# One layer of a hybrid decoder on 8 cores: one group of softmax exponentials and three row steps of the feed-forward blocks change their place in the instruction order

### What does this kernel compute?

```
u = rms_norm(h, attn_norm)
gq, gk, gv, gg, ga, sq, sk, sv = split_cols(u @ w_in)
o_gla = gla_group(gq, gk, gv, gg, ga, ...)
o_swa = swa_sink_group(sq, sk, sv, sinks, positions)   # softmax over [scores, sink]
h = h + concat(o_gla, o_swa) @ w_out
h = h + conv_ffn(rms_norm(h, ffn_norm), ...)
return rms_norm(h, final_norm)

def conv_ffn(x, w_gate, w_up, conv_w, conv_b, w_down):
    gte = x @ w_gate                                   # (512, 5632)
    conv = conv_b + sum over 3 taps of conv_w[tap] * gte shifted
    h = silu(conv) * (x @ w_up)
    return h @ w_down
```

### What was edited?

It has two parts. `swa_exp(0, 1)` and `swa_sink(0)`, the second group of the first softmax, move from step 154 to step 151 of ScalarE's order (`S_EXP`). In the blocks, `gate_columns`, `hidden` and `hidden_lo` of VectorE keep their slot but go from behind the splits of that step to ahead of them; `hidden_hi` of ScalarE goes from the first step of slot 2, ahead of the splits, to the first step of slot 1, behind the splits. No instruction is added or removed, and no wait is changed.

```
-S_MAX, S_EXP = ((136, 141), (169, 171)), ((142, 154), (171, 172))
+S_MAX, S_EXP = ((136, 141), (169, 171)), ((142, 151), (171, 172))
...
@@ ScalarE's loop, ahead of the splits
-                if j == 2 and c == 0 and kind == "up":
-                    hidden_hi(b)
@@ ScalarE's loop, behind the splits
                 _, j, (kind, b) = ffn_at(w)
+                if j == 1 and kind == "up":
+                    hidden_hi(b)
                 if j == 2 and kind == "gate":
                     conv_start(b)
@@ VectorE's loop, ahead of the splits
+            if w >= W_FFN + 4 and c == 0:
+                _, j, (kind, b) = ffn_at(w)
+                if kind == "gate" and j == 1:
+                    gate_columns(b)
+                if kind == "up" and j == 1:
+                    hidden(b)
+                if kind == "up" and j == 2:
+                    hidden_lo(b)
             for q in splits_at(s):
                 split_lo(q)
@@ VectorE's loop, behind the splits
             if w >= W_FFN + 4 and c == 0:
                 _, j, (kind, b) = ffn_at(w)
-                if kind == "gate" and j == 1:
-                    gate_columns(b)
                 if kind == "gate" and j == 3:
                     conv_taps(b)
-                if kind == "up" and j == 1:
-                    hidden(b)
-                if kind == "up" and j == 2:
-                    hidden_lo(b)
```

### What did one profiled run look like?

The page is one execution under the profiler, slowest core; times in us unless marked ns, Lnnn a source line. Parts: engine busy times, 40 slices in busy tenths (PEclk is TensorE's granted clock), DMA queues, the critical chain, the costliest instruction groups (busy, mean ns, idle before and its releaser), DMA issues.

```text
span 665.0 us, 6555 instructions; the slowest of 8 cores (659.9 to 665.0 us)
## 1 busy us (share of the span) xinstructions
PE 600.3 (90%) x2488; PEld 370.8 (56%) x2488; DVE 385.3 (58%) x449; ACT 344.1 (52%) x399; POOL 101.8 (15%) x78
## 2 busy tenths in 40 slices
PE   3999999999998989999998989898987898978954
PEld 2788733347997555354564646464542636454543
DVE  2896314044686776646556666555645648354784
ACT  3752052154687575546464646363635555263774
POOL 1672116710002000200101010101010100001032
PEclk9999999999997999999999999898998999978998
DMA  8955699589698999999999999999999999999951
GB/s 251 340 188 185 230 323 343 208 268 330 219 327 271 313 319 344 340 343 340 340 333 346 345 337 339 339 342 343 340 342 341 335 344 342 338 338 336 336 181 32
DMA packets 28864, 201.96 MB, mean 304 GB/s; under 512 B 3294, under 2 KB 3550, under 8 KB 4894
## 3 DMA queue, kind: packets, MB, share of 16 engines
q1 hardware_dynamic: 28496, 200.07, 89.0%
q0 software_dynamic: 256, 1.20, 0.7%
q10 hardware_dynamic: 80, 0.26, 0.2%
HBM read 201.00 MB, written 0.52 MB: 303 GB/s over the span
## 4 chain that ended last, share of the span: by engine, by line
PE 58%; DMA 12%; ACT 11%; DVE 9%; issue 8%; POOL 1%; SPq 0%; POOLq 0%; ACTq 0%; DVEq 0%
PE ps L1408 17%; DMA raw_keys<-ws 5%; PE ps L1426 5%; PE ps L1418 5%; PE ps L1307 5%; PE ps L1308 5%; PE ps L1309 5%; DMA raw_late<-ws 5%; PE ps L1356 4%; PE ps L1368 4%; ACT whi L700 4%; ACT whi_extra L700 3%; DVE low_own L973 3%; PE ps L1362 2%; DVE conv L1201 2%
## 5 line engine op out<-in xcount | busy, mean ns | idle before, releaser
L973 DVE TENSOR_TENSOR low_own<-raw_own,whi 128x1024 fp32r<-128x1024 f32 (+2 forms) x46 | 64.0, 1407 | 40.6 <-ACT whi L700 40.5
L653 POOL TENSOR_TENSOR silu<-silu,rstd_bcast 128x256 f32<-128x256 f32 x11 | 25.3, 2298 | 342.2 <-ACT silu L863 342.2
L700 ACT ACTIVATE whi<-raw_own 128x1024 fp32r<-128x1024 f32 (+2 forms) x46 | 53.2, 1167 | 37.8 <-PE ps L1309 23.1
L1408 PE MATMUL ps<-raw_own,query_rows 128*66 128x512 f32 x160 | 71.7, 596 | 0.0
L1426 PE MATMUL ps<-whi,hiddenT 128*128 128x512 f32 x88 | 41.5, 472 | 16.2 <-DVE hiddenT L1218 16.2
L973 DVE TENSOR_TENSOR low_own<-raw_own,whi_extra 128x2048 fp32r<-128x2048 f32 (+1 forms) x19 | 41.3, 2179 | 24.9 <-ACT whi_extra L700 24.9
L1408 PEld LDWEIGHTS ps<-raw_own,query_rows 128*66 128x66 f32 x160 | 22.1, 140 | 43.4 <-issue 43.1
L1307 PE MATMUL ps<-uT_hi,whi 128*128 128x512 f32 (+1 forms) x96 | 35.2, 367 | 10.6 <-DVE low_own L973 10.6
L1418 PE MATMUL ps<-whi,ub 128*128 128x512 f32 x88 | 35.8, 407 | 0.0
L1309 PE MATMUL ps<-uT_lo,whi 128*128 128x512 f32 (+1 forms) x96 | 34.9, 363 | 0.0
L700 ACT ACTIVATE whi_extra<-raw_own 128x2048 fp32r<-128x2048 f32 (+1 forms) x19 | 34.3, 1809 | 0.0
(11 more groups left out here) (357 smaller groups left out, 1452.9 us busy)
## 6 DMA issues: line engine op xcount, KB each, us to landing
raw_own<-ws SPq DMA_DIRECT2D x87, 1024.0 KB, 19.3
raw_late<-ws SPq DMA_DIRECT2D x18, 1024.0 KB, 31.2
raw_decay<-ws SPq DMA_DIRECT2D x11, 1024.0 KB, 24.9
raw_sums<-ws SPq DMA_DIRECT2D x10, 1024.0 KB, 23.2
raw_scored<-ws SPq DMA_DIRECT2D x10, 1024.0 KB, 27.4
raw_keys<-ws SPq DMA_DIRECT2D x9, 1024.0 KB, 28.5
raw_gated<-ws SPq DMA_DIRECT2D x9, 1024.0 KB, 29.8
raw_mixed<-ws SPq DMA_DIRECT2D x8, 1024.0 KB, 31.5
```

Of the source, the lines that this page charges most:

```text
L653: pool.tensor_tensor(sg[:, :, :], sg[:, :, :], rB2[:, 0:OWN].rearrange("p (o t) -> p o t", o=1) .broadcast_to([P, 4, OWN]), ALU.mult).then ...
L700: act.activation(piece(whi, p), piece(raw, p), ACT.Copy).then_inc(hi_done, 1)
L973: dve.tensor_tensor(piece(low, p), piece(raw, p), piece(whi, p).bitcast(F32), ALU.subtract).then_inc(lo_done, 1)
L1408: ins = pe.matmul(ps[0][0:Q, :], uf[:, kt, :], unsplit(w, c), start=first, stop=last, skip_group_check=True)
```

### How fast was the old version?

| what | value |
|---|---|
| median of 3 runs | 668.14 us (667.21 to 692.6) |
| the profiled execution | 666.88 us |
| its span on the slowest core (core 3) | 665.0 us |
| spans of the 8 cores | 659.9 to 665.0 us |
| TensorE busy | 600.3 us, 90% of the span |
| VectorE busy | 385.3 us, 58% |
| ScalarE busy | 344.1 us, 52% |
| GpSimd busy | 101.8 us, 15% |
| moved by DMA | 201.96 MB, mean 304 GB/s |

### Faster or slower?

The edit saved 0.83% of the run time.

The changed kernel took 661.4 us (median of 7 runs, 659.45 to 664.21), the kernel before 668.14. The ratio measured between the two kernels is 0.9917, with a 95% interval of 0.9898 to 0.9937: 0.6 to 1.0% faster, inside 2%. The forecast was 663.5 with a range of 659.5 to 668.

The account below looks back on a forecast made before the run. Weight loads at 340 GB/s were taken to bound the feed-forward blocks. Core 2's 664.8 less 0.3 and 4.2 gave 660.3; plus 1.9, 662.2; plus 1.3 to the median, 663.5 us, range 659.5 to 668.

Parts of the forecast that it names:

- the sign: Whole kernel: faster, from a median of 668.14 us to 663.5 us.
- the first softmax: Second group of exponentials, before the load-bound stretch: closing core 2's idle DMA hole gains 0.3 us.
- the last block: Tail after the last loads, core 2: hidden tile's low part comes earlier, gaining 3.7 to 4.9 us, taken as 4.2.
- rival 2: Before the stretch, 212 to 250 us: fuller queues raise the rate to 340 GB/s, 3.1 us more, 660.4 us; chance 0.15.
- The softmax on the engines: First softmax: exponentials 1.96 us earlier, transposes wait 0.8 us instead of 2.76, new wait of 0 to 0.5 us.
- the upper case: First softmax: if the shorter wait avoids the clock's fall, slot 39 ends 3.2 to 3.7 us earlier.
- both of my cases: Slot 39 ends 3.2 to 3.7 us earlier if the clock's fall is avoided, otherwise 1.5 to 2.
- Landings on core 2 earlier by over 1 us: Weight loads on core 2: forecast to land 0.3 us earlier; over 1 us was listed as showing the prediction wrong.
- Full blocks: Row steps in the load-bound blocks: saved engine waits turn into waits for loads, worth 0.
- 1 (the multiply's 4.46 is its own): Last block: GpSimd's multiply keeps its 4.46 us, total gain only 1.6 us, 666.5 us; chance 0.13.
- 3 (the row steps bring under 1 us): Row steps end behind another wait, a last load or the splits: under 1 us in all, 667.5 us; chance 0.10.
- 4 (slower by clock): Last full block: TensorE's idle time gathers in one wait and its clock falls, 671.6 to 675.6 us; chance 0.05.

Follow-up runs that it names:

- rows_full: Kernel before with the row steps moved in column blocks 0 to 9 only, last block and exponentials as before: 666.83 us, ratio 0.9992.
- rows_last: Kernel before with the row steps moved in the last column block (10) alone, exponentials as before: 661.86 us, ratio 0.9931.
- exp_only: Kernel before with only the second group of exponentials moved to step 151, row steps as before: 662.78 us, ratio 0.9933.
- last_low: Kernel before with only the hidden tile's low part of block 10 moved ahead of its slot's low parts: 663.08 us, ratio 0.9967.
- rows_only: Changed kernel with the exponentials back at step 154, all row steps moved: 662.83 us, ratio 0.9936 against the kernel before.

### Why was the prediction right or wrong?

The time fell inside the range, and the sign was right. The sum was not: of 4.5 us on core 2 I had put 0.3 on the first softmax and 4.2 on the last block, and the runs gave 3.6 +-0.8 and 2.9 +-0.5. Two errors of opposite sign, 3.3 too little and 1.3 too much, cancelled in part, and that is luck. The forecast's own bounds, 662.9 to 664.1 with 1 us of scatter, missed 661.4; it is inside the range because the range took in rival 2.

**The softmax on the engines: right.** Transposes wait 0.83 us (0.8 forecast), the new wait for the gated product is 0.47 (0 to 0.5), and the clock does not fall. On core 3 the next loads go out 210.12 - 206.47 = 3.65 us earlier, the upper case (slot 39 ends 3.2 to 3.7 us earlier). By the three cores on which the clock held in spite of the longer wait, the larger part of the gain (an estimated 2.4 of 3.3 us) goes with the clock. I had priced the clock at 1.7 us on the engine and then let it count for nothing, since both of my cases closed the hole.

**"So I count 0.3": the step that failed.** I priced the early part by the idle share of the DMA engines in one window of one core, the second slowest, as the whole chip's gain. Two things were wrong in it. First the core: the slowest changes from run to run, so what counts is all cores. Before, the share from 200 to 250 us was 0.93 to 0.99, in the mean 0.956, which is 2.2 us idle, not 0.3; I had read core 3's hole of 2.6 us and set it aside. Second the measure: a share near 1 is not the full rate. On core 2 the share was 0.99 before and 0.99 after and the rate 319 and 333 GB/s. Over the groups of five kernels the share rose from 0.949 to 0.997 (2.4 us) and the bytes by 3.3 us; the remaining 0.9 us is rate within a busy share. That was rival 2's mechanism, which I gave 0.15; its own 3.1 us for the rate alone was too much, but its 660.4 us is nearer to 661.4 than my figure. "Landings on core 2 earlier by over 1 us" was on my list of what would show me wrong, and raw_keys' landing on core 2 did come 5.4 us earlier; but most of that (4.7 us) is that core's spread in the first 200 us, so one core of one execution couldn't have shown it either way.

**Full blocks: right.** Worth 0 by forecast; rows_full measured -0.2 +-0.7, with the waits for loads grown.

**The last block: right in mechanism, over-sized.** The hidden tile's low part came 3.8 us earlier relative to the multiply (3.7 forecast), the multiply took 2.19 (2.2), TensorE's last wait 1.70 (near 2). The time took 2.9 +-0.5 of it. I took 4.2, toward the 4.9 of a clock that stays up and VectorE as the limit. The clock did stay up, and VectorE's last low part ended 12.1 us behind the multiply's start (12.25 forecast). What I had too small is the way from there to the last eviction: 1.1 us in my sum (651.0 - 649.9), 2.35 in the trace (644.54 to 646.89), since behind the last matmuls ScalarE takes the third eviction, a square of line 875 and then the fourth. That makes 3.8 of the 4.9 where nothing else waits. And I left out what GpSimd issues behind its multiply. The gain's load now goes out 2.3 us earlier against the multiply's start, into the last weight loads, and ScalarE waits 0.2 to 4.1 us for raw_decay. I had asked who waits for the multiply, but not what stands behind it on GpSimd. rows_last shows the same wait (3.27 us on core 3), exp_only and last_low show it on one core of sixteen, before on two of eight. In the mean of the eight cores the stretch from the multiply to the last eviction is 18.8 us before, 16.1 in rows_only and 14.5 with that load held back, so on the traces the load takes some 1.6 us of a possible 4.3. In the time, holding it back brought 1.1 +-0.5 us in the mean of the two pairs.

**The rivals.** 1 (the multiply's 4.46 is its own): false, by last_low. 2: see above. 3 (the row steps bring under 1 us): false, 2.9 +-0.5. 4 (slower by clock): not seen; the window from 250 to 638 us of core 2 has 0.97 against 0.96, and its last block 1.00.

**Do the parts add?** 3.6 + 2.9 = 6.5 +-0.9 us, together 6.0 +-0.6 and 5.7 +-0.6. Within the intervals they do.

### What carries over to other kernels?

In a stretch bound by loads, read the rate beside the busy share, and on all cores: a share of 0.99 at 319 GB/s where the kernel elsewhere holds 340 still had time to give here, and it came when TensorE, on whose progress the next loads' issue hangs, waited less and kept its clock. When an engine is freed earlier, list what it issues next, its DMAs above all, and what they will run beside. With eight cores of which another is slowest in each run, judge and forecast by the mean span; its intervals here were +-0.5 to 0.8 us, those of the timed ratio +-1.2 to 1.9.

### What did the runs show of the hardware?

- Over the same 50 us of 1 MB loads a DMA share of 0.99 or more went with 319 GB/s on two cores (core 2 of before, core 3 of rows_only) and with 326 to 343 on cores of the kernels with step 151 or 149.
- A GpSimd multiply that needs 1.04 us at its best took 2.19 to 2.20 us beside one VectorE low part of 2.3 us, and 4.46 beside a run of them without a gap, ending about 0.6 us behind the last in each case.
- One 512 KB load from GpSimd's queue beside the last 1 MB loads of another queue held up the last of these until ScalarE waited 0.2 to 4.1 us for it; behind them, the wait was 0 to 0.6 us.
- Behind an idle time of 2.7 us TensorE's granted clock fell on 37 of 40 cores (0.79 or 0.89 over 200 to 216 us), behind 0.83 us on none of 40. Over 200 to 250 us the cores whose clock fell moved 14 to 26 GB/s less than the three whose clock held.
